# Eight of 22 block pairs of the second down projection in seven products, with the raw weight sums on VectorE

### Which function is being tuned?

```
def conv_glu(hn, w_up, conv_w, conv_b, w_down):
    up = hn @ w_up                                  # (256, 2048) @ (2048, 11264)
    gate, val = jnp.split(up, 2, axis=-1)
    gate = dwconv_centred(gate, conv_w, conv_b)
    return (jax.nn.gelu(gate, approximate=True) * val) @ w_down   # (256, 5632) @ (5632, 2048)
...
h = h + rmsnorm(mix, mix_norm_post[i])
hn = rmsnorm(h, ffn_norm_pre[i])
ff = conv_glu(hn, w_ffn_up[i], ffn_conv_w[i], ffn_conv_b[i], w_ffn_down[i])
h = h + rmsnorm(ff, ffn_norm_post[i])
gate = jax.nn.sigmoid(rmsnorm(h, ple_norm_pre[i]) @ w_ple_gate[i])
h = h + rmsnorm(gate * (p[i] @ w_ple[i]), ple_norm_post[i])
# a second block of two layers follows (attention with forget gates, retention); all in f32
```

### What does the change do?

Both column pairs of the second down projection take block pairs 0 to 3 in seven products instead of 0 and 1. The x mixtures of its pairs 2 and 3 are made at its start (those of 0 and 1 stay in the up projection). The four sums of raw weights of each group, in both down projections, move from GpSimd to VectorE and are placed four uses ahead of their group instead of seven.

```diff
@@ -91,9 +91,9 @@
     return turns[:lead], groups, turns[at:]
 
 
-PLANS = ((plan((0, 1, 2, 3), 2, (2, 2, 2, 2)), plan((0, 1, 2, 3), 2, (2, 2, 2, 2))), (plan((0, 1), 6, (2, 2)), plan((0, 1), 4, (2, 2))))
+PLANS = ((plan((0, 1, 2, 3), 2, (2, 2, 2, 2)), plan((0, 1, 2, 3), 2, (2, 2, 2, 2))), (plan((0, 1, 2, 3), 4, (2, 2, 2, 0)), plan((0, 1, 2, 3), 2, (2, 2, 2, 2))))
 IN_PAIRS = (0, 1)
-MIXES = ()
+MIXES = (2, 3)
 
 
 def layout():
@@ -167,6 +167,8 @@
     def paired_out(kind, operand, mat, k, *plans, mixes=()):
 
         begun = len(uses) - 1
+        for i, p in enumerate(mixes):
+            mix(len(uses) + 2 + 4 * i, 1, p)
         for c, (start, groups, end) in zip((0, 2), plans):
             pair = [begin(kind, c + j, operand, "natural", 512) for j in range(2)]
             touched = set()
@@ -185,7 +187,7 @@
             for p, *between in groups:
                 first, last, row = p == groups[0][0], p == groups[-1][0], k + 2 * p
                 a = part("upper", row, 0, first)
-                late(max(a - 7, begun + 2) if k else a - 7, "sums", a)
+                late(a - 4, "sums", a)
                 part("lower", row + 1, 0, first)
                 for piece in between[:1]:
                     plain(*piece)
@@ -196,8 +198,6 @@
             late(d + 1, "fold", kind, c, d)
             late(d + 2, "fold_end", kind, c)
             late(d + (5 if k else 2), kind, pair[0])
-            for p, *after in mixes if c == 0 else ():
-                mix(d, 1, p, *after)
             for piece in end:
                 plain(*piece)
         return len(uses) - 1
@@ -783,9 +783,9 @@
                     if before < JOINED:
                         q.wait_ge(*x_low.of("xa", 0, sum(STARTS[before]) - 1))
                     if uses[before].part == "upper":
-                        q.wait_ge(*pool_val.of("sum", before, 2))
+                        q.wait_ge(*vec_val.of("sum", before, 2))
                     elif uses[before].part == "lower":
-                        q.wait_ge(*pool_val.of("sum", before - 1, 4))
+                        q.wait_ge(*vec_val.of("sum", before - 1, 4))
                 sp.dma_start(raw[turn % NRAW][:, 0:n], src).then_inc(raw_in[turn % NRAW], 16)
 
             def load_natural(i):
@@ -1308,9 +1308,9 @@
             def split(i):
                 r, hi, _ = pieces(i)
                 if uses[i].part == "pair_sums":
-                    q.wait_ge(*pool_val.of("sum", group_of(i), 2))
+                    q.wait_ge(*vec_val.of("sum", group_of(i), 2))
                 elif uses[i].part == "full_sums":
-                    q.wait_ge(*pool_val.of("sum", group_of(i), 4))
+                    q.wait_ge(*vec_val.of("sum", group_of(i), 4))
                 else:
                     q.wait_ge(*landed(i))
                 if i >= NHL:
@@ -2208,6 +2208,24 @@
                             x = xt(f % 22)
                             q.wait_ge(*x_high.of("ff", f))
                             tt(x[:, T:2 * T], vbuf[f % 4], f32(x[:, 0:T]), ALU.subtract).then_inc(*x_low("ff", f))
+                    elif step == "sums":
+                        a, = k
+                        pair, full = sums[uses[a].block.kind, uses[a].block.arg]
+                        earlier = [i for i, s in enumerate(uses[:a]) if s.part == "full_sums"]
+                        if earlier:
+                            q.wait_ge(*w_low.of(earlier[-1]))
+                        if uses[a].first:
+                            q.wait_ge(*(x_low.of("ff", 21 if uses[a].block.arg else 0) if uses[a].block.kind == "down0"
+                                        else piece_tile.of("used", XA_FREE[1])))
+                        above, below = [raw[turn_of[i] % NRAW] for i in (a, a + 1)]
+                        q.wait_ge(*landed(a))
+                        tt(pair[:, 0:512], above[:, 0:512], above[:, 512:1024], ALU.add).then_inc(*vec_val("sum", a, 1))
+                        q.wait_ge(*landed(a + 1))
+                        tt(pair[:, 512:1024], above[:, 512:1024], below[:, 512:1024], ALU.add).then_inc(*vec_val("sum", a, 2))
+                        q.wait_ge(*vec_val.of("sum", a, 1))
+                        tt(full[:, 0:512], pair[:, 0:512], below[:, 512:1024], ALU.add).then_inc(*vec_val("sum", a, 3))
+                        q.wait_ge(*vec_val.now())
+                        tt(full[:, 512:1024], full[:, 0:512], below[:, 0:512], ALU.add).then_inc(*vec_val("sum", a, 4))
                     elif step == "mixed_low":
                         half, p = k
                         m = mixed_set(half, p)
@@ -2584,24 +2602,6 @@
                         tt(v[1], upper[:, 0:128], v[0], ALU.subtract).then_inc(*pool_val("mixed", half, p, 2))
                         q.wait_ge(*pool_val.now())
                         tt(v[3], lower[:, 0:128], v[1], ALU.subtract).then_inc(*pool_val("mixed", half, p, 4))
-                    elif step == "sums":
-                        a, = k
-                        pair, full = sums[uses[a].block.kind, uses[a].block.arg]
-                        earlier = [i for i, s in enumerate(uses[:a]) if s.part == "full_sums"]
-                        if earlier:
-                            q.wait_ge(*w_low.of(earlier[-1]))
-                        if uses[a].first:
-                            q.wait_ge(*(x_low.of("ff", 21 if uses[a].block.arg else 0) if uses[a].block.kind == "down0"
-                                        else piece_tile.of("used", XA_FREE[1])))
-                        up, low = [raw[turn_of[i] % NRAW] for i in (a, a + 1)]
-                        q.wait_ge(*landed(a))
-                        tt(pair[:, 0:512], up[:, 0:512], up[:, 512:1024], ALU.add).then_inc(*pool_val("sum", a, 1))
-                        q.wait_ge(*landed(a + 1))
-                        tt(pair[:, 512:1024], up[:, 512:1024], low[:, 512:1024], ALU.add).then_inc(*pool_val("sum", a, 2))
-                        q.wait_ge(*pool_val.of("sum", a, 1))
-                        tt(full[:, 0:512], pair[:, 0:512], low[:, 512:1024], ALU.add).then_inc(*pool_val("sum", a, 3))
-                        q.wait_ge(*pool_val.now())
-                        tt(full[:, 512:1024], full[:, 0:512], low[:, 0:512], ALU.add).then_inc(*pool_val("sum", a, 4))
                     elif step == "fold_end" and k[0] == "down1":
                         kind, c = k
                         for t in range(2):
```

### What does the profiler show before the change?

The page is one execution under the profiler, slowest core; times in us unless marked ns, Lnnn a source line. Parts: engine busy times, 40 slices in busy tenths (PEclk is TensorE's granted clock), DMA queues, the critical chain, the costliest instruction groups (busy, mean ns, idle before and its releaser), DMA issues.

```text
span 2356.0 us, 30426 instructions
## 1 busy us (share of the span) xinstructions
PE 2344.2 (100%) x12070; PEld 1986.9 (84%) x12070; DVE 1609.3 (68%) x1999; ACT 1215.1 (52%) x1627; POOL 413.3 (18%) x356
## 2 busy tenths in 40 slices
PE   9999999999999999999999999999999999999999
PEld 7898888888888888888788888887888888888887
DVE  7987578779977777775765656658666655666656
ACT  6886464445544444475555555535444444443542
POOL 1261026326433233400000100001000000000000
PEclk9999999999999999999999999999999999999999
DMA  8566555665666566665566565565656666556653
GB/s 298 189 207 209 193 184 188 204 189 185 210 196 188 189 188 213 196 202 174 181 188 206 169 205 169 177 182 177 187 182 182 214 190 197 181 175 195 183 179 125
DMA packets 127614, 450.40 MB, mean 191 GB/s; under 512 B 14288, under 2 KB 18016, under 8 KB 126960
## 3 DMA queue, kind: packets, MB, share of 16 engines
q1 hardware_dynamic: 127472, 448.46, 60.1%
HBM read 446.26 MB, written 2.15 MB: 190 GB/s over the span
## 4 chain that ended last, share of the span: by engine, by line
PE 96%; DVE 2%; ACT 1%; DMA 1%; issue 0%; SPq 0%; ACTq 0%; DVEq 0%
PE bank L885 94%; DVE wlo L1774 1%; DMA raw<-in_w 0%; PE bank L1052 0%; DVE hn L1777 0%; ACT whi L1318 0%; PE bank L1304 0%; PE bank L1233 0%; PE bank L1252 0%; DMA row_sums<-S 0%; ACT hT L1471 0%; DVE xa L1774 0%; DMA hn<-row_sums 0%; DVE ev L1777 0%; DVE xa L1777 0%
## 5 line engine op out<-in xcount | busy, mean ns | idle before, releaser
L1774 DVE TENSOR_TENSOR wlo<-raw,whi 128x1024 fp32r<-128x1024 f32 (+2 forms) x811 | 1039.0, 1288 | 648.1 <-ACT whi L1318 645.9
L1318 ACT ACTIVATE whi<-raw 128x1024 fp32r<-128x1024 f32 (+2 forms) x813 | 846.5, 1047 | 876.3 <-PE bank L885 844.2
L885 PE MATMUL bank<-xa,whi 128*128 128x512 f32 (+1 forms) x2912 | 850.7, 377 | 3.7 <-DVE xa L1777 3.7
L885 PE MATMUL bank<-whi,xa 128*128 128x512 f32 x2048 | 639.1, 393 | 2.2 <-DVE wlo L1774 1.7
L885 PEld LDWEIGHTS bank<-xa,wlo 128*128 128x128 f32 x2656 | 498.0, 188 | 105.0
L885 PE MATMUL bank<-xa,wlo 128*128 128x256 f32 (+1 forms) x2656 | 539.9, 278 | 0.0
L885 PEld LDWEIGHTS bank<-xa,whi 128*128 128x128 f32 x2912 | 445.3, 189 | 10.7 <-issue 4.3
L885 PEld LDWEIGHTS bank<-whi,xa 128*128 128x128 f32 x2048 | 380.0, 188 | 80.1 <-DVE wlo L1774 2.7
L885 PE MATMUL bank<-whi,xb 128*128 128x512 f32 x1416 | 437.3, 390 | 0.0
L885 PE MATMUL bank<-wlo,xa 128*128 128x512 f32 x1024 | 399.4, 390 | 0.0
L885 PEld LDWEIGHTS bank<-whi,xb 128*128 128x128 f32 x1416 | 264.8, 188 | 55.5 <-DVE wlo L1774 0.3
(11 more groups left out here) (277 smaller groups left out, 1556.3 us busy)
## 6 DMA issues: line engine op xcount, KB each, us to landing
raw<-in_w SPq DMA_DIRECT2D x803, 512.0 KB, 3.7
hn<-row_sums SPq DMA_DIRECT2D x16, 256.0 KB, 4.3
hT<-in_ln_rows SPq DMA_DIRECT2D x2, 2048.0 KB, 8.3
raw<-in_w SPq DMA_DIRECT2D x9, 256.0 KB, 3.5
S<-in_x SPq DMA_DIRECT2D x4, 512.0 KB, 8.1
hT<-in_x SPq DMA_DIRECT2D x1, 2048.0 KB, 9.0
S<-row_sums SPq DMA_DIRECT2D x16, 128.0 KB, 4.3
out<-S SPq DMA_DIRECT2D x8, 256.0 KB, 2.5
```

Of the source, the lines that this page charges most:

```text
L885: return pe.matmul(o, w, x, start=start, stop=stop, skip_group_check=True)
L1318: act.activation(hi, r, ACT.Copy).then_inc(*w_high(i))
L1774: return dve.tensor_tensor(o, x, y, op)
```

### How long did it take before?

| what | value |
|---|---|
| time, median of 3 (lowest to highest) | 2358.93 us (2358.43 to 2359.98) |
| the profiled execution: time, span | 2357.8 us, 2356.0 us |
| PE busy | 2344.2 us (100%), 12070 matmuls, granted clock at its full 2.4 GHz throughout |
| DVE busy | 1609.3 us (68%) |
| ACT busy | 1215.1 us (52%) |
| POOL busy | 413.3 us (18%) |
| chain that ended last | PE 96%, DVE 2%, ACT 1%, DMA 1% |
| L1774 DVE wlo<-raw,whi | x811, 1039.0 us, mean 1288 ns |

### Did it help?

The kernel now needs 0.64% more time.

The changed kernel takes 2374.34 us (median of 4 runs, 2371.4 to 2375.93), the kernel before 2358.72 in the same runs: 1.0064 times as long, with a 95% interval of 1.0051 to 1.0076, or 15.6 us more. 2359.3 had been predicted.

The account below looks back on a forecast made before the run. TensorE was taken to set the time around both down projections. Saved products and a new wait nearly cancel: 2358.9 - 2.7 + 2.9 = 2359.1 us; the stated forecast was 2359.3 us, range 2354.5 to 2364.5.

Parts of the forecast that it names:

- The step that failed: End of the second projection's last column pair: 5 plain pieces, 13.7 us, follow the last combined pair, against 15.5 us to evacuation.
- the late evacuation: Behind the second down projection: third block's evacuation begins 1.8 us after the stage's end, fourth follows; row sums 4.5 us later.
- The wait behind the stage: At the first transposes after the second down projection: TensorE waits about 2.9 us for late row sums.
- The sums on VectorE: In each group of both down projections: VectorE needs 9.8 us against TensorE's 10.3 us, so it keeps up, narrowly.
- The strongest way to slower: Splits on VectorE stay at 1.45 us, 16 groups want 10.8 us instead of 10.3: 2367 us; slower overall had chance 0.2.
- The saved products: Second down projection: four more pairs in seven products save 12 matmuls, 2.7 us of TensorE's time on the path.

### Why was the prediction wrong?

**The main cause.** With eight block pairs in seven products the plan of the first column pair leaves 4 plain pieces (of 12 matmuls each), 10.9 us, between its last seven-product pair and the next column pair, where before there were 9, 24.7 us. All four banks of a column pair are in use, and the next column pair's first matmul writes the bank of the first column block. Before that bank is free, the side banks of the seven products are folded on VectorE, GpSimd joins the fold to the first half's output (7.2 us), and VectorE evacuates the second block and then the first. TensorE stood 12.23 us there, of 15.6 us lost in all, and 1.9 us more went because its clock had fallen to 1.2 GHz by then. Putting the last pair that late in the kernel before, with no work added, cost 12.85 us, with a wait of 10.35 us; moving it forward in the changed kernel, to 7 pieces before the end, cut the wait to 0.55 us and the time by 8.5 us. Evacuating the first block ahead of the second cut the wait to 8.49 us.

**The step that failed.** The prediction saw that a fold close to the end of a column pair holds up what follows, and worked it out for the end of the second pair (5 pieces instead of 11) from the right rows. It did not ask the same of the first pair, where 9 pieces became 4. It had read 15.5 us from the last pair's product to the start of the evacuation, so 15.5 us of chain against 10.9 us of work, with two evacuations behind it, could have been had from its own numbers. The forecast of 2359.1 us left out a term of 14 us, the wait and its low clock. It had also thought of the banks nowhere: it let the late evacuation reach TensorE only by the norm and the transposes.

**The wait behind the stage: near in size, by another path.** Behind the second column pair the prediction had TensorE wait 2.9 us, for row sums that come late, at the transposes. Measured were 1.75 + 0.40 us, and most of it, the 1.75, came at the first matmul after the stage, which writes into the same banks. That the size came near is in part luck: the path that set it had not been named.

**The sums on VectorE: right that it keeps up, narrowly.** The prediction put VectorE's work at 9.8 us in each group of 10.3 us. In the kernel before, with four pairs, moving the sums alone gave a ratio of 1.0000 (0.999 to 1.0009). With eight pairs TensorE waited once for a split, 0.73 us. The strongest way to slower that was named, splits of 1.45 us in every group, did not happen: in the first down projection the splits fell from a mean of 1.67 us to 1.24 with GpSimd quiet, and TensorE waited for nothing there. Taken with the eight pairs the move was even a help: with the sums put back on GpSimd the kernel took 2384.4 us instead of 2374.3.

**The saved products: right.** 12 matmuls at 0.228 us were put at 2.7 us. Between the first matmul of the second down projection and the first transpose the changed kernel spent 121.2 us outside waits and low clock, the kernel before 122.9: 1.7 us are to be seen. Most of the other 1.0 us lies at the edges of the four waits, where the waits as shown are too short. A matmul's row lasts 0.39 us (the last one before the long wait begins at 959.87), though the next one otherwise begins 0.23 us after it, so that 0.16 us before each wait counts as work; and behind the waits of 0.73 and 1.75 us the first two matmuls take 0.57 and 0.53 us to the next start instead of 0.45. Together that is 0.8 us.

**What remains when the order is mended.** With 7 pieces behind the last pair of both column pairs the kernel took 2364.5 us, still 6 us more than before. From the first matmul of the second down projection to the first transpose behind it, that profile has 128.5 us, 5.6 more than before: waits of TensorE of 4.95 us (1.41 for splits, 3.54 for evacuations), 1.7 us of lower clock behind one of them, less 1.1 us that is to be seen of the saved products. None of the orders tried brings the gain out, and whether one exists stays open. Pieces put behind the last pair are taken from between the groups; the waits for splits of 2.00 us (7 pieces behind the first column pair alone) and 1.41 us (behind both), against 0.73 us in the changed kernel, suggest that VectorE misses them there.

### What carries over to other kernels?

Where an accumulation is finished by a chain on other engines, count the work that stands behind it against the length of that chain, at every seam where the bank or buffer is used again, not only at the end of the stage: here it was 10.9 us of work against more than 20 us of chain. More of a cheaper product is worth nothing if it takes away the plain work that hid the chain. And look first at the size of the prize: three matmuls per pair, 2.7 us in all, cannot pay for a wait of 12.23 us and the 1.9 us of lower clock behind it, nor for the waits of 4.95 us that were left in the best order tried.

### What did the runs show of the hardware that was not expected?

TensorE's clock fell in a wait of 12.23 us, and the first nine matmuls after it cost 1.9 us more than at the full clock. In two other runs matmuls soon after waits of 2.00, 2.33 and 3.60 us ran at 1.2 GHz as well (two took 1.05 us where two take 0.62), which cost about 1.7 us each time. After the wait of 3.60 us the granted clock was still 1.00 as TensorE went on (1025 to 1026 us) and 0.50 only from 1027 to 1030 us, while it was at work. After the wait of 1.75 us in the changed kernel it stayed at 1.00. The records show the two levels 0.50 and 1.00 and, over stretches that hold a change, values between. The Trainium skill, "TensorE: Matmul & The Clock Gate", section "What's actually happening", gives just these two states, 1.2 and 2.4 GHz, and the trace agrees.

VectorE is slowed beside GpSimd by more than its splits had shown (1.67 us against 1.24): a pair of 512-column sums on VectorE took 3.43 us beside GpSimd's join and 1.28 us elsewhere in the same run. The Trainium skill, "SBUF — State Buffer", section "Who interferes with whom", says that a VectorE instruction with two SBUF inputs contends with a GpSimd instruction that reads SBUF; the trace agrees, with 2.7 times the time. The Trainium skill, "Perfetto Trace Analysis", section "Optimizing Scalar/DVE Operations", warns that moving work between these two might not help, as they share a read port. Here the move from GpSimd to VectorE gave a ratio of 1.0000 with four pairs and 10 us less with eight.
